# w_ada and w_in in contiguous units, with shift and scale summed along rows of features

## The diff under test

The host puts w_ada and w_in in memory in the order in which they are loaded, so each unit is one contiguous block. For shift and scale w_ada is transposed: a unit holds 128 features as partitions with all 2048 weights of each along the row. VectorE multiplies it by silu(c), which now stands in all partitions (`csb`), and sums along the row in one instruction, which gives the 128 values of the feature block with bias and gain. Shift of the first four feature blocks (`ON_PE`) is left untransposed and summed on TensorE as 16 products of one column each. The x of a feature block is modulated as soon as its shift and scale are there, four blocks ahead of the product row. Shift and scale of the FFN are summed in the same way, so the column sums on TensorE fall away. The vectors of parameters come as columns from the host; before, they were loaded as rows and turned on TensorE. The two gates are accumulated as before.

```diff
+def first_units():
+
+
+    units = [(kind, t) for t in range(AHEAD) for kind in ("scale", "shift")]
+    for k in range(KT):
+        t = k + AHEAD
+        if t < KT and t in ON_PE:
+            units += [("shift", t), ("row", k), ("scale", t)]
+        else:
+            units += [("row", k)] + [("scale", t), ("shift", t)] * (t < KT)
+    return units
+
+
+FIRST = first_units()
...
+def ada_units(w):
+
+
+
+    units = np.empty((6, KT, P, D), np.float32)
+    for n in range(6):
+        part = w[:, n * D:(n + 1) * D]
+        if n in BA_SIXTHS:
+            units[n] = part.T.reshape(KT, P, D)
+        else:
+            units[n] = part.reshape(KT, P, D)
+    for t in ON_PE:
+        units[0, t] = w[:, t * P:(t + 1) * P].reshape(KT, P, P).transpose(1, 0, 2).reshape(P, D)
+    return units.reshape(6 * D, D)
...
+def w_in_units(w):
+
+
+    first = np.concatenate([w[:, 0:C_QG], w[:, C_AG:C_RG], w[:, C_QG:C_QG + 7 * P]], axis=1)
+    second = []
+    for parts in WIN_PARTS:
+        part = np.concatenate([w[:, c:c + n] for c, n in parts], axis=1)
+        second.append(part.reshape(4, 4, P, CW).transpose(0, 2, 1, 3).reshape(4 * P, D))
+    second.append(w[:, IN1 - P:IN1].reshape(KT, P, P).transpose(1, 0, 2).reshape(P, D))
+    return np.ascontiguousarray(first), np.concatenate(second)
...
-    def ada_columns(u, acc, q, j):
+    def mod_sum(u, to, b, g):
+
 
         dve.wait_ge(landed[u % RING], landed_at(u, 0, 0))
-        at_least(dve, raw_done, 2 * u)
-        cols = slice(q * CW, (q + 1) * CW)
-        for n in range(4):
-            op = dve.scalar_tensor_tensor(acc[:, cols], raw[:, u % RING, n * CW:(n + 1) * CW], csil[:, 4 * j + n:4 * j + n + 1],
-                                          acc[:, cols], ALU.mult, ALU.add)
-            if n < 3:
-                dve_link(op)
-            else:
-                op.then_inc(raw_done, 2)
+        unit = raw[:, u % RING, :]
+        return dve.tensor_tensor_reduce(unit, unit, csb[:, :], g, b, ALU.mult, ALU.add, to)
+
+    def b_col(n, t):
+        return bcol[:, KT * n + t:KT * n + t + 1]
 
     def w_in_row(k):
 
...
     def shift_f(lo, hi):
 
         for n in range(lo, hi):
-            ada_add(U_ADAC[n], gateF, csil[:, n:n + 1])
+            mod_sum(U_ADAC[n], mods[:, 2, n:n + 1], b_col(2, n), 1.0).then_inc(raw_done, 2)
...
-        dve.wait_ge(sem("ada_sum"), 2)
-        dve.tensor_copy(mods[:, 2, :], pb[:, 2, 0:KT]).then_inc(sem("ada_out"), 1)
...
-        for m in range(8):
-            mod_load(0, m)
-        for k in range(KT):
-            row_load(k)
-            if k < 12:
-                mod_load(k // 4 + 1, 2 * (k % 4))
-                mod_load(k // 4 + 1, 2 * (k % 4) + 1)
...
+        pe_units = 0
+        taken = {}
+        for u, (kind, t) in enumerate(FIRST):
+            if u >= RING:
+                before = FIRST[u - RING]
+                if before in taken:
+                    sp.wait_ge(sem("gemv"), taken[before])
+                else:
+                    sp.wait_ge(raw_done, FIRST_DONE[before])
+            if kind == "row":
+                src, to = w_in[t * P:(t + 1) * P, :], raw[:, u % RING, 0:IN_A]
+            else:
+                at = (KT if kind == "scale" else 0) + t
+                src, to = w_ada[at * P:(at + 1) * P, :], raw[:, u % RING, :]
+                if kind == "shift" and t in ON_PE:
+                    pe_units += 1
+                    taken[kind, t] = pe_units
+            sp.dma_start(to, src).then_inc(landed[u % RING], 16)
+        for n in range(16):
+            load_slab(U_WIN + 2 * n, a["w_in_second"], n * P)
+            ada_load(U_WIN + 2 * n + 1, 2, n * P)
+        load_slab(U_WIN + 32, a["w_in_second"], 16 * P)
...
+        def gemv(t):
+            u = FIRST_AT["shift", t]
+            pe.wait_ge(landed[u % RING], landed_at(u, 0, 0))
+            for k in range(KT):
+                last = mm(pb[:, 7, SEQ + t:SEQ + t + 1], raw[:, u % RING, k * P:(k + 1) * P], csil[:, k:k + 1],
+                          start=(k == 0), stop=(k == KT - 1))
+            last.then_inc(sem("gemv"), 1)
+
+        pe.wait_ge(sem("csilu"), 1)
+        for t in range(AHEAD):
+            gemv(t)
+        pe.wait_ge(raw_done, FIRST_DONE["shift", AHEAD - 1])
...
+        pe.wait_ge(raw_done, FIRST_DONE["shift", AHEAD - 1])
         pe_turn_rows(0)
...
-        for q in range(4):
-            pe.wait_ge(raw_done, 2 * mod_unit(q, 7) + 2)
-            at_least(pe, sem("mod_out"), q)
-            for n, acc in ((0, adaA), (1, adaB)):
-                for k in range(4 * q, 4 * q + 4):
-                    last = mm(pb[:, 7, KT * n + k:KT * n + k + 1], acc[:, k * P:(k + 1) * P], ones[:, 0:1], start=True, stop=True)
-            last.then_inc(sem("mod_sum"), 1)
-            pe.wait_ge(sem("x_split"), q + 1)
-            for k in range(4 * q, 4 * q + 4):
-                w_in_row(k)
+        for k in range(KT):
+            t = k + AHEAD
+            if t in ON_PE:
+                pe.wait_ge(raw_done, FIRST_DONE["shift", max(n for n in ON_PE if n < t)])
+                gemv(t)
+            pe.wait_ge(sem("x0_split"), k + 1)
+            w_in_row(k)
...
-        ada_cols(adaB2, 0)
-        pe.wait_ge(sem("ada_out"), 3)
         pe_turn_rows(1)
...
+        def modulate(t):
+            act.wait_ge(raw_done, FIRST_DONE["shift", t])
+            for to in (xh, xf):
+                last = act.activation(to[:, t, 0:SEQ], xf[:, t, 0:SEQ], ACT.Identity, scale=mods[:, 1, t:t + 1],
+                                      bias=mods[:, 0, t:t + 1])
+            last.then_inc(sem("modulated0"), 1)
...
+        dve_link(dve.tensor_tensor(csb[:, :], csb[:, :], sigc[:, :], ALU.mult))
+        dve.wait_ge(sem("csig"), 2)
+        dve.tensor_tensor(csil[:, :], csil[:, :], col("c", 0, KT), ALU.mult).then_inc(sem("csilu"), 1)
...
+        def x_rest(t):
+            dve.wait_ge(sem("modulated0"), t + 1)
+            dve.tensor_tensor(xl[:, t, 0:SEQ], xf[:, t, 0:SEQ], xh[:, t, 0:SEQ].bitcast(F32),
+                              ALU.subtract).then_inc(sem("x0_split"), 1)
+
+        def scale_of(t):
+            mod_sum(FIRST_AT["scale", t], mods[:, 1, t:t + 1], b_col(1, t), col("g_pre_mix", t)).then_inc(raw_done, 2)
+
+        def shift_of(t):
+            if t in ON_PE:
+                dve.wait_ge(sem("gemv"), ON_PE.index(t) + 1)
+                op = dve.tensor_tensor(mods[:, 0, t:t + 1], pb[:, 7, SEQ + t:SEQ + t + 1], b_col(0, t), ALU.add)
+            else:
+                op = mod_sum(FIRST_AT["shift", t], mods[:, 0, t:t + 1], b_col(0, t), 1.0)
+            op.then_inc(raw_done, 2)
+
+        for n, name in ((1, "g_pre_mix"), (3, "g_pre_ffn")):
+            b = bcol[:, KT * n:KT * (n + 1)]
+            dve_link(dve.scalar_tensor_tensor(b, b, 1.0, col(name, 0, KT), ALU.add, ALU.mult))
+        scale_of(0)
+        scale_of(1)
         for t in range(NT):
             dve_normed_row(0, t)
-        for m in range(6, 8):
-            mod_add(0, m)
+        scale_of(2)
+        scale_of(3)
+        dve.wait_ge(sem("gemv"), AHEAD)
+        dve.tensor_tensor(mods[:, 0, 0:AHEAD], pb[:, 7, SEQ:SEQ + AHEAD], bcol[:, 0:AHEAD],
+                          ALU.add).then_inc(raw_done, 2 * AHEAD)
         for k in range(KT):
             row_lo(k)
-            if k % 4 == 0:
-                mods_of(k // 4)
-            if k < 12:
-                mod_add(k // 4 + 1, 2 * (k % 4))
-            if k % 4 == 0:
-                x_rest(k // 4)
-            if k < 12:
-                mod_add(k // 4 + 1, 2 * (k % 4) + 1)
+            if k + AHEAD < KT:
+                scale_of(k + AHEAD)
+            for t in (0, 1) if k == 0 else (2, 3) if k == 1 else ():
+                x_rest(t)
+            if k + AHEAD < KT:
+                shift_of(k + AHEAD)
+            if k and k + AHEAD - 1 < KT:
+                x_rest(k + AHEAD - 1)
...
+        for k in range(KT):
+            if k:
                 for hh in range(2):
-                    split_lo(U_WOUT + 2 * j, W_WOUT + 2 * j + hh, hh, i, 8)
-                ada_add(U_WOUT + 2 * j + 1, adaB2, csil[:, bass.ds(i * 4 + j, 1)], i, 8)
+                    split_lo(U_WOUT + 2 * k, W_WOUT + 2 * k + hh, hh)
+            last = mod_sum(U_WOUT + 2 * k + 1, mods[:, 3, k:k + 1], b_col(3, k), col("g_pre_ffn", k))
+            last.then_inc(raw_done, 2)
```

More of the change, by code:

```diff
@@ L75 @@
 U_ADA = 0
-U_WIN = 48
+U_WIN = 3 * 16
 _U_MLA = U_WIN + 2 * 16 + 1
@@ L112, in with_ada, with first_done, add @@
     return 3 * (n // 2) + n % 2
[L115 to L122, removed]
+IN_A = C_QG + GRANK + 7 * P
+AHEAD = 4
+ON_PE = (0, 1, 2, 3)
+def first_units():
[8 more added lines that the diff above has]
+FIRST = first_units()
+FIRST_AT = {item: u for u, item in enumerate(FIRST)}
+def first_done():
+    done, n = {}, 0
+    def add(*items):
+        nonlocal n
+        for item in items:
+            n += 2
+            done[item] = n
+    add(*[("scale", t) for t in range(AHEAD)])
+    n += 2 * AHEAD
+    done.update({("shift", t): n for t in range(AHEAD)})
```

(147 more changed lines are left out.)

35 lines of the change are left out of this document (9 added, 26 removed).

## The computation

```python
ada = jax.nn.silu(c) @ w_ada[l] + b_ada[l]          # w_ada: 2048 x 12288
shift_m, scale_m, gate_m, shift_f, scale_f, gate_f = [
    t[:, None, :] for t in jnp.split(ada, N_MOD, axis=-1)]
h = rms_norm(x, g_pre_mix[l]) * (1.0 + scale_m) + shift_m
z = h @ w_in[l]
...
x = x + gate_m * rms_norm(o, g_post_mix[l])
h = rms_norm(x, g_pre_ffn[l]) * (1.0 + scale_f) + shift_f
```

## Where the time went without the edit

| what | value |
|---|---|
| time, median of 3 (lowest to highest) | 2609.34 us (2607.59 to 2613.43) |
| the profiled execution: time, span | 2610.78 us, 2609.0 us |
| busy share of the span: PE, DVE, ACT | 92%, 61%, 41% |
| mean granted clock | 0.946 |
| moved by the transfers over the span | 504.25 MB, 193 GB/s |
| first product row of w_in waits for the rest of x (chain of waits) | ends at about 54 us |
| L363, adds of 512 columns into adaA and adaB, 0 to 175 us | 64 and 64, 96.2 us |
| w_out stage: TensorE L441 in the chain of waits | 434.07 us, for 89.13 us |

### Profiler output for the unedited kernel

The page is one execution under the profiler, slowest core; times in us unless marked ns, Lnnn a source line. Parts: engine busy times, 40 slices in busy tenths (PEclk is TensorE's granted clock), DMA queues, the critical chain, the costliest instruction groups (busy, mean ns, idle before and its releaser), DMA issues.

```text
span 2609.0 us, 42677 instructions
## 1 busy us (share of the span) xinstructions
PE 2411.2 (92%) x16632; PEld 2238.3 (86%) x16632; DVE 1582.0 (61%) x1725; ACT 1077.2 (41%) x1255; POOL 133.4 (5%) x255
## 2 busy tenths in 40 slices
PE   3679977989999999999899999997999999999997
PEld 3679856889999889997689997597999988999975
DVE  6978769865554466754554895345665554555545
ACT  3343442354444334443443533335544443343433
POOL 1000001200000100001200000000000011000011
PEclk8889987989999999999989998589999999999998
DMA  9978826945555568864455551044455545555542
GB/s 321 329 238 327 292 113 242 367 149 182 188 184 186 193 219 280 283 216 173 150 162 170 169 177 65 1 134 158 134 188 180 186 181 193 178 177 189 181 177 97
DMA packets 190574, 504.25 MB, mean 193 GB/s; under 512 B 10793, under 2 KB 21814, under 8 KB 167942
## 3 DMA queue, kind: packets, MB, share of 16 engines
q1 hardware_dynamic: 188320, 496.66, 55.5%
q0 software_dynamic: 880, 3.51, 0.5%
q10 hardware_dynamic: 1288, 2.92, 0.3%
HBM read 500.96 MB, written 2.10 MB: 193 GB/s over the span
## 4 chain that ended last, share of the span: by engine, by line
PE 86%; DVE 9%; ACT 3%; issue 2%; DMA 1%; POOL 0%; DVEq 0%; ACTq 0%; POOLq 0%
PE pb L441 22%; PE pb L427 17%; PE pb L429 17%; PE pb L428 17%; DVE adaA L363 2%; DVE adaB L363 1%; DVE wlo L349 1%; PE pb L921 1%; PE pb L406 1%; PE pb L408 1%; PE pb L407 1%; PE pb L539 1%; PE pb L927 1%; DVE x L1422 1%; DMA raw<-w_ada 1%
## 5 line engine op out<-in xcount | busy, mean ns | idle before, releaser
L349 DVE TENSOR_TENSOR wlo<-raw,whi 128x1024 fp32r<-128x1024 f32 (+2 forms) x750 | 904.4, 1216 | 790.6 <-ACT whi L337 790.4
L337 ACT ACTIVATE whi<-raw 128x1024 fp32r<-128x1024 f32 (+2 forms) x750 | 781.6, 1051 | 1180.9 <-PE pb L429 720.5
L427 PE MATMUL pb<-xh,whi 128*128 128x256 f32 (+2 forms) x3760 | 1068.0, 284 | 9.1 <-DVE accf L1485 3.2
L429 PE MATMUL pb<-xh,wlo 128*128 128x256 f32 (+2 forms) x3760 | 1066.7, 284 | 0.0
L428 PE MATMUL pb<-xl,whi 128*128 128x256 f32 (+2 forms) x3760 | 1066.6, 284 | 0.0
L427 PEld LDWEIGHTS pb<-xh,whi 128*128 128x128 f32 x3760 | 713.4, 190 | 11.0 <-issue 4.2
L428 PEld LDWEIGHTS pb<-xl,whi 128*128 128x128 f32 x3760 | 714.6, 190 | 0.0
L429 PEld LDWEIGHTS pb<-xh,wlo 128*128 128x128 f32 x3760 | 713.2, 190 | 0.0
L441 PE MATMUL pb<-whi,stg 128*128 128x512 f32 x1664 | 450.1, 392 | 10.9 <-DVE hb L1455 5.1
L441 PEld LDWEIGHTS pb<-whi,stg 128*128 128x128 f32 x1664 | 314.1, 189 | 78.2 <-DVE hb L1455 6.4
L441 PE MATMUL pb<-wlo,stg 128*128 128x512 f32 x832 | 257.7, 391 | 0.0
(11 more groups left out here) (392 smaller groups left out, 1837.8 us busy)
## 6 DMA issues: line engine op xcount, KB each, us to landing
raw<-w_ada SPq DMA_DIRECT2D x96, 1024.0 KB, 6.4
raw<-w_in SPq DMA_DIRECT2D x53, 1024.0 KB, 5.1
raw<-w_ffn_gate SPq DMA_DIRECT2D x44, 1024.0 KB, 5.2
raw<-w_ffn_up SPq DMA_DIRECT2D x44, 1024.0 KB, 5.2
raw<-w_ffn_down SPq DMA_DIRECT2D x44, 1024.0 KB, 4.8
raw<-w_gate SPq DMA_DIRECT2D x44, 1024.0 KB, 5.1
raw<-w_up SPq DMA_DIRECT2D x44, 1024.0 KB, 5.2
raw<-w_down SPq DMA_DIRECT2D x44, 1024.0 KB, 4.7
```

The lines of the kernel that those rows point to most:

```text
L337: act.activation(to, src, ACT.Copy).then_inc(hi_ready, 1)
L349: dve.tensor_tensor(to, src, hi, ALU.subtract).then_inc(raw_done, 1)
L427: mm(o, whi[:, s, t], xh[:, k, c0:c1], start=(k == 0), stop=False)
L429: last = mm(o, wlo[:, s, t], xh[:, k, c0:c1], start=False, stop=(k == KT - 1))
```

## Expected

The prediction took VectorE and the transfers, not TensorE, to bound the kernel to about 184 us. Gains of about 13, 5 and 3 us sum to 21 us, giving 2588 us, range 2572 to 2606 us with 8 chances in 10.

## On the chip

New time over old: 0.9964, so close to no change.

The changed kernel takes 2601.02 us (median of 10, 2597.04 to 2604.99) against 2610.44 us for the kernel before (median of 10, 2607.34 to 2613.43): ratio 0.9964, 95% interval 0.9955 to 0.9974. It is 9.4 us faster. The prediction said 2588 us, 22 us faster, with a range that ended at 2606 us; the time lies in the range, the gain is less than half of it. The profiled execution took 2600.27 us, with a span of 2598.4 us (before 2609.0 us).

What follows compares the result with a forecast made beforehand.

Steps and rivals of the forecast that it cites:

- The kernel before is bound by VectorE in the first stage, and the fused sum costs 2.35 us: To about 184 us VectorE, busy 18.6 of 20 us, and the transfers bind; 28 fused sums take about 68 us.
- The rival: Fused sums at 2 ns a column cost 4.2 us each, giving 2665 us; chance of a slower kernel 0.10.
- Behind VectorE the transfers become the limit, 8.0 us a row, and the first stage ends 13 us earlier: First stage: VectorE needs 7.6 us a row, transfers about 8.0; row products end near 171 us, not 184.
- The transfers are a limit before, at 357 GB/s, and after, at 369 to 380 GB/s: First stage: 3.0 MB a row take 8.4 us at 357 GB/s, about 8.0 at 369 to 380 with 8 KB rows.
- The contiguous units of the second part of w_in give 3 us: Second part of w_in: contiguous units give perhaps 3 us, as TensorE bounds it.
- The start gains nothing, the first product of a row comes at 57 us: Start: turning x waits for the eighth unit; first product row at 57 us, 54 before; transfers stalled until 52 us.
- The product rows need no longer wait in fours: End of first stage: the last five product rows, at 5.3 us each, end near 171 us.
- The column products between w_out and the FFN give 5 us: Between w_out and FFN: 32 one-column products of 0.2 us net leave the chain, about 5 us.

## Review

### Why the prediction was right in direction and wrong in size

The main cause of the measured outcome: the sums, which kept VectorE full in the first stage, became cheaper, 2.38 us in one fused instruction instead of four pieces of 0.75 us, but the new order on ScalarE puts a wait of 1.62 us into nearly every row. VectorE's work in a row fell to 7.0 us, and the row takes 8.61 us, where a row inside a group of four took 8.52 us before. With an extra instruction that brought each of the 24 sums back to about its old cost the changed kernel took 2621.07 us, 20.1 us more than without, so the cheaper sums are worth 20 us. With the same kernel but ScalarE rounding the next row of w_in before it modulates, it took 2586.85 us, so the order costs 14.2 us. The contiguous layout, put alone on the kernel before, took 2612.04 us against 2609.33 us and gained nothing.

What the first stage still gained, 6.1 us, is by the two traces this: 8.8 us lost at the start, 5.9 us won over twelve rows and 9.0 us behind them. The kernel before stopped for each new quarter of x: one row in four took it 10.7 to 11.7 us instead of 8.52 us, and ahead of the last four product rows the stop took 5.3 us, after which TensorE's products ran at a granted clock of 0.88, against 1.00 in the changed kernel. These shares are read from the traces; the end of the groups of four was not tried alone.

The steps of the prediction, one by one:

- **The kernel before is bound by VectorE in the first stage, and the fused sum costs 2.35 us.** Right. The price was forecast from a pass over 2048 columns in the trace before; it measured 2.38 us. The rival, a fused sum that takes 2 ns a column and makes the kernel slower, fell with that. The page "VectorE: DVE Perf Modes" of the Trainium skill, section "The TRN2 errata", says that such an instruction pays a fixed cost beside its columns; the trace agrees: four passes over 512 columns took 3.01 us, one over 2048 took 2.35 us, about 0.2 us for each instruction saved.
- **Behind VectorE the transfers become the limit, 8.0 us a row, and the first stage ends 13 us earlier.** This is the step that failed first. The row took 8.60 us, and not because of the transfers: with half of the bytes of the sums left out it still took 8.60 us, at a share of 0.68. VectorE's own work of a row was forecast as 7.6 us and is 7.0. What was missed is the order of two engines' programs: ScalarE waits for the shift of the block four rows ahead before it rounds the next row, and VectorE waits for that rounding. Adding up each engine's work can't show it, as neither engine is full. Twelve rows of 0.6 us are the 7 us that the first stage fell short: its end came 6.1 us earlier, not 13. The transfers would not have held it at 8.0 us either: with ScalarE's order mended a row took 7.4 us.
- **The transfers are a limit before, at 357 GB/s, and after, at 369 to 380 GB/s.** Wrong as well. With the order mended the transfers moved 416 GB/s in 20 us at a share of 1.01. The 357 GB/s at the same share are one window of 20 us; over three whole rows (56.15 to 81.73 us) the kernel before moved 322 GB/s at a share of 0.95, and its own start shows 417 GB/s at 1.05 (4 to 12 us). The 369 GB/s came from the w_out stage, where TensorE was busy for 88.93 of 89 us: that is what the stage asked for, not what the transfers can do. The page "DMA: Bandwidth & Descriptors" of the Trainium skill, section "Bandwidth", has 425 GB/s for one core alone in large transfers and a ceiling of 435 at the ports; the 416 agree with it. The same section gives about 358 GB/s as what each core of a pair gets when both stream, and as the side that binds loads from HBM; in that run, with one core at work, it does not bind.
- **The contiguous units of the second part of w_in give 3 us.** They gave nothing: the changed kernel led by 6.1 us at the start of that part and by 6.2 us at its end. The prediction had itself said that TensorE bounds that part. The layout alone, put on the kernel before, took 2612.04 us against 2609.33 us, and this part of it 1.7 us more than before.
- **The start gains nothing, the first product of a row comes at 57 us.** Nearly right, 58.1 us against 53.2 before. The four sums on TensorE are part of it: with all eight sums on VectorE the kernel took 2597.35 us.
- **The product rows need no longer wait in fours.** Right, and it is what the first stage gained: VectorE takes the rest of the 13th row 2.9 us later than before, yet the row products end 6.1 us earlier.
- **The column products between w_out and the FFN give 5 us.** Wrong. They stood in the chain of waits of the kernel before, 32 instructions (two for each of 16 products) and 6.97 us long, and their going shortened the way by 0.3 us. Put back into the changed kernel they left it at 20.30 us against 20.31, as the second row block of x was being made meanwhile, and the kernel took 2602.14 us against 2601.02. A chain names one path; it doesn't say how near the next one is. Their going did give about 1.5 us behind it, which the prediction did not have: after them the first FFN products ran at a granted clock of 0.53 (before, 543.8 to 547.3 us), near the lower level of 1.2 GHz, and without them at 1.00, the level of 2.4 GHz (after, 536.2 to 541 us). With the products put back that clock was 0.67 over 5.2 us, and the 1.5 us were gone (276.36 us to the first slabs of w_ffn_down, against 274.89 us).
- **The way into w_out.** Not forecast, 2 us earlier. Before, TensorE waited there for VectorE's copy of the column sums of shift, which VectorE made after the second split of the first w_out unit; this wait is gone with the change. It was read from the code and the chain, and not tried alone.

Where the forecast had 13 + 5 + 3 = 21 us, the two traces show 6 + 0.3 + 0 and some 3 us that it did not have. That 2601 us still lies within 2572 to 2606 us says little for the mechanism: the range was wide, two of the three terms gave next to nothing, and the first gave half.

### What to carry to other kernels

When a change takes work off the engine that is full (here VectorE), look for the next limit in the order of waits and not only in the sums of work: follow one turn of the loop through every engine and ask what each stands in front of while it waits. Here putting the rounding of the next row ahead of the modulation, on an engine that is busy 41% of the time, was worth 14.2 us, more than the 9.4 us of the change itself. An instruction in the chain of waits is worth what the second longest path leaves of it, and a high share of the transfers is no limit until fewer bytes give a shorter time. A rate read from a stage that another engine bounds is a demand, and a rate read from a window that does not hold whole turns of the loop can be too high: 357 GB/s in one, 322 GB/s over three turns.

### What was not expected of the hardware

The same bytes for each row took a DMA share of 0.95 to 0.96 in strided units with runs of 2 KB (kernel before, three groups of three whole rows, 322 to 329 GB/s) and 0.89 to 0.93 in contiguous ones (the same layout put alone, 322 to 331 GB/s), with the rows inside a group at 8.5 us in both. The transfers reached 416 GB/s over 20 us (80 to 100 us of the kernel with the rounding first). A product of one column over 128 x 128 weights is two instructions on TensorE. At the start of the changed kernel they took 0.22 us each, 6.9 us for the 16 products of one feature block, three times VectorE's 2.38 us for the same sum. The profile shows a granted clock of 1.00 there (31.5 to 45.3 us), yet 0.22 us is also what they took at 0.50 (528 to 535 us of the kernel before), and 16 such instructions took 1.83 us, 0.11 us each, at 1.00 in the kernel before (from 119.0 us). Why the start of the changed kernel ran at the slow price while the record shows the upper level of 2.4 GHz is open. Products of 256 columns came every 0.12 us at 1.00 (536.9 us of the changed kernel) and every 0.21 us near 0.50 (544.4 us of the kernel before).
